# A decoder step on one core: the compressed-branch pages laid out by the launch code in the order of the first layer's operand

### What does this kernel compute?

```python
CMP_BLOCK, CMP_STRIDE = 32, 16        # PAGE_SIZE 128, N_KV_HEADS 4, HEAD_DIM 64, DEPTH 1

def compress(rows, pos, w1, w2):
    Bn, L = rows.shape[:2]
    n_cmp = (L - CMP_BLOCK) // CMP_STRIDE + 1
    idx = jnp.arange(n_cmp)[:, None] * CMP_STRIDE + jnp.arange(CMP_BLOCK)[None, :]
    blocks = rows[:, idx] + pos[:, None, :]
    flat = jnp.swapaxes(blocks, 2, 3).reshape(Bn, n_cmp, N_KV_HEADS, CMP_BLOCK * HEAD_DIM)
    return jax.nn.gelu(flat @ w1) @ w2

def compress_kv(cmp_rows, lp):
    kc = rms_norm(compress(cmp_rows[..., 0, :], lp['cmp_pos'][0], lp['cmp_w1'][0], lp['cmp_w2'][0]), lp['qk_norm'][1])
    vc = compress(cmp_rows[..., 1, :], lp['cmp_pos'][1], lp['cmp_w1'][1], lp['cmp_w2'][1])
    return kc, vc
...
    # cmp_pool: (N_PHYS = 160, DEPTH, PAGE_SIZE, N_KV_HEADS, 2, HEAD_DIM); page_table: (8, 16)
    past_cmp = cmp_pool[page_table, layer].reshape(Bn, P, N_KV_HEADS, 2, HEAD_DIM)
    kc, vc = compress_kv(jnp.concatenate([past_cmp.astype(cmp_new.dtype), cmp_new], axis=1), lp)
```

### What was edited?

The launch code makes a copy of the whole compressed-branch cache in which each page is a 128 x 512 array: the partition is (row parity, feature), the column is (key or value, head, row pair within a half block, half block). A page is now brought by one transfer of 128 rows of 2 KB. The first layer reads the page buffer directly, in runs of 8 columns per page. Page transposes and the copies behind them are left out for the eight sampled sequences; the prompt, whose rows the kernel itself computes, keeps 8 transposes and two copies. A load now waits for the second half of the products of the sequence two before. On ScalarE the move of the second half comes ahead of the key norm's square root. Buffer sizes in bytes of the pages stay; `cmp_xT` shrinks from 16 KB to 4 KB per partition.

```diff
@@ -445,10 +445,7 @@
     u = b % 2
     for j in range(odd, NPG, 2):
         r = eng.value_load(m.ptab[0:1, b * NPG + j:b * NPG + j + 1], min_val=0, max_val=N_PHYS - 1)
-        page = io["cache_kv_cmp"][bass.ds(r, 1)].rearrange("n l (p q) h k d -> q p (n l h k) d", q=2)
-        for r2 in range(2):
-            eng.dma_start(view(m.cmp_pages[u][(j % 2) * 64:(j % 2) * 64 + 64, j // 2, r2 * HD:], (P, 8), (1, HD)),
-                          page[r2]).then_inc(m.cmp_pages_in[odd][u], 16)
+        eng.dma_start(m.cmp_pages[u][:, j, :], io["cmp_turned"][bass.ds(r, 1)].rearrange("n p c -> p (n c)")).then_inc(m.cmp_pages_in[odd][u], 16)
 
 
 def compress_weights(sp, m, io):
@@ -472,16 +469,9 @@
 
 
     def __init__(self, s, m):
-        self.tiles = 8 if s < NB else 1
-        self.hb = 16 * self.tiles
+        self.tiles = 16 if s < NB else 2
+        self.hb = 8 * self.tiles
         self.blocks = self.hb - 1
-        self.groups = 2 * self.tiles
-        heads_before = 4 * sum(h < s for h in HEADS_IN)
-        first = 16 * s + heads_before
-        second = first + self.tiles + (4 if s in HEADS_IN else 0)
-        self.first = (first, second)
-        self.heads = first + self.tiles
-        self.end = second + self.tiles
         self.pages = m.cmp_pages[s % 2]
         if s < NB:
             self.kc = m.kc_s[:, s * 2 * NC_S:(s + 1) * 2 * NC_S]
@@ -490,13 +480,16 @@
             self.kc, self.vc = m.kc_p[:], m.vc_p[:]
 
 
+FROM_PROMPT = 4 * len(HEADS_IN)
+
+
 def phase_compress(nc, m, io):
 
     kv_flat = NKV * 2 * HD
     with ExitStack() as ctx:
         sb = lambda n, sh: ctx.enter_context(nc.sbuf_tensor(n, sh, F32))
         psm = lambda n, sh: ctx.enter_context(nc.psum_tensor(n, sh, F32))
-        xT, late, pre, gel = sb("cmp_xT", [P, 4 * 8 * P]), sb("cmp_late_half", [P, 512]), sb("cmp_pre", [P, 512]), sb("cmp_gelu", [P, 512])
+        xT, late, pre, gel = sb("cmp_xT", [P, 2, 512]), sb("cmp_late_half", [P, 512]), sb("cmp_pre", [P, 512]), sb("cmp_gelu", [P, 512])
         ksq, kinv = sb("cmp_ksq", [P, 2 * NC_S]), sb("cmp_kinv", [P, 2 * NC_S])
         posb = sb("cmp_posb", [P, 1])
         hw = sb("head_work", [P, NH, HD])
@@ -522,10 +515,10 @@
             m.store(sp, dram(io["s_kv_cmp"], 0, (kv_flat, NTS), (1, kv_flat)), m.proj[:NTS, 2, O_KV:O_KV + kv_flat])
             load_compress_pages(sp, m, io, 1, 0)
             for b in range(2, NB):
-                sp.wait_ge(turned, seqs[b - 2].end)
+                sp.wait_ge(halves, 2 * b - 2)
                 load_compress_pages(sp, m, io, b, 0)
             sp.wait_ge(m.p_cmp_out, 32)
-            sp.wait_ge(turned, seqs[NB - 2].end)
+            sp.wait_ge(halves, 2 * NB - 2)
             for r2 in range(2):
                 sp.dma_start(view(m.cmp_pages[0][:, 0, r2 * HD:], (P, 8), (1, HD)),
                              dram(io["p_kv_cmp"], r2 * 512, (1024, P), (HD, 8), (1, HD))).then_inc(m.p_pages_in, 16)
@@ -534,7 +527,7 @@
         def _(pool):
             for b in range(1, NB):
                 if b > 1:
-                    pool.wait_ge(turned, seqs[b - 2].end)
+                    pool.wait_ge(halves, 2 * b - 2)
                 load_compress_pages(pool, m, io, b, 1)
 
         @block.tensor
@@ -544,34 +537,34 @@
                     pe.wait_ge((stored_v, stored_a)[n % 2], (n - 4) // 2 + 1)
                 return tps[:, n % 4, :]
 
-            def turn(q, kv):
-                for g in range(q.tiles):
-                    out = bank(q.first[kv] + g)
-                    for c in range(4):
-                        h, j = divmod(4 * g + c, q.tiles)
-                        pair = q.pages[:, j, (h * 2 + kv) * P:(h * 2 + kv + 1) * P]
-                        mm = pe.transpose(out[:, c * P:(c + 1) * P], pair, m.const("by_pair"))
-                    mm.then_inc(turned, 1)
+            def turn_prompt(kv):
+
+                out = bank(FROM_PROMPT + kv)
+                for h in range(NKV):
+                    mm = pe.transpose(out[:, h * P:(h + 1) * P], m.cmp_pages[0][:, h // 2, (h % 2 * 2 + kv) * P:][:, :P], m.const("by_pair"))
+                mm.then_inc(turned, 1)
 
             def turn_heads(q, t):
                 r = ROWS[t]
                 pe.wait_ge(pairs_ready, t + 1)
                 for g in range(4):
-                    out = bank(q.heads + g)
+                    out = bank(4 * t + g)
                     for c in range(3):
                         mm = pe.transpose(out[:, c * P:c * P + r], view(hw[:r, 2 * (3 * g + c), :], (1, P)), m.const("ident")[:r, :r])
                     mm.then_inc(turned, 1)
 
             def half_blocks(s, q, kv):
-                done = q.first[kv] + q.tiles
-                pe.wait_ge(stored_v, (done + 1) // 2)
-                pe.wait_ge(stored_a, done // 2)
+                if s == PROMPT:
+                    pe.wait_ge((stored_v, stored_a)[kv], FROM_PROMPT // 2 + 1)
                 if s:
                     pe.wait_ge(summed, 2 * s - 1 + kv)
                 for rp in range(8):
-                    mov = view(xT[:, rp * 16:], (q.tiles * P, NKV), (P, q.tiles), (1, 16))
-                    mm = pe.matmul(view(zps[:, kv, :], (q.hb, NKV), (16, q.tiles), (1, 16)), m.w1[:, kv, rp, :], mov,
-                                   start=(rp == 0), stop=(rp == 7))
+                    if s == PROMPT:
+                        mov, out = view(xT[:, kv, rp * 16:], (P, NKV), (1, 16)), view(zps[:, kv, :], (16, NKV), (1, 16))
+                    else:
+                        mov = view(q.pages[:, 0, kv * 256 + rp * 8:], (64, NKV), (512, NPG), (1, 8))
+                        out = view(zps[:, kv, :], (q.hb, NKV), (8, NPG), (1, 8))
+                    mm = pe.matmul(out, m.w1[:, kv, rp, :], mov, start=(rp == 0), stop=(rp == 7))
                 mm.then_inc(halves, 1)
 
             def second_layer(s, q):
@@ -603,32 +596,30 @@
             for s, q in enumerate(seqs):
                 if s == PROMPT:
                     pe.wait_ge(m.p_pages_in, 32)
+                    turn_prompt(0)
+                    turn_prompt(1)
                 else:
                     for odd in range(2):
-                        pe.wait_ge(m.cmp_pages_in[odd][s % 2], (s // 2 + 1) * (16 * NPG))
-                turn(q, 0)
+                        pe.wait_ge(m.cmp_pages_in[odd][s % 2], (s // 2 + 1) * (8 * NPG))
                 half_blocks(s, q, 0)
                 if s:
                     second_layer(s - 1, seqs[s - 1])
                 if s in HEADS_IN:
                     turn_heads(q, HEADS_IN.index(s))
-                turn(q, 1)
+                half_blocks(s, q, 1)
                 if s:
                     key_sums(s - 1, seqs[s - 1])
-                half_blocks(s, q, 1)
             second_layer(NB, seqs[NB])
             key_sums(NB, seqs[NB])
 
-        def store_turned(eng, copy, q, kv, me, sem):
-            for g in range(q.tiles):
-                n = q.first[kv] + g
-                if n % 2 == me:
-                    eng.wait_ge(turned, n + 1)
-                    copy(xT[:, g * 512:(g + 1) * 512], tps[:, n % 4, :]).then_inc(sem, 1)
+        def store_prompt(eng, copy, me, sem):
+            n = FROM_PROMPT + me
+            eng.wait_ge(turned, n + 1)
+            copy(xT[:, me, :], tps[:, n % 4, :]).then_inc(sem, 1)
 
         def store_heads(eng, copy, q, t, me, sem):
             for g in range(4):
-                n = q.heads + g
+                n = 4 * t + g
                 if n % 2 == me:
                     eng.wait_ge(turned, n + 1)
                     copy(m.qkT[:, 3 * g:3 * g + 3, t * P:t * P + ROWS[t]], view(tps[:, n % 4, :], (P, 3), (1, ROWS[t]))).then_inc(sem, 1)
@@ -680,7 +671,7 @@
                 v.mark(dve.tensor_tensor(q, q, view(rstd[:r, t, :], (1, NQ), (0, HD)), ALU.mult))
                 v.link(dve.tensor_tensor(k, k, view(rstd[:r, t, NQ:], (NKV, 2), (1, NKV), (0, HD)), ALU.mult))
                 if t:
-                    dve.wait_ge(turned, seqs[HEADS_IN[t - 1]].heads + 4)
+                    dve.wait_ge(turned, 4 * t)
                 for p in range(2):
                     v.mark(dve.tensor_tensor(view(hw[:r, 8 * p, :], (HD, 2), (2 * HD, G), (1, HD)),
                                              view(m.proj[:r, t, O_Q + p * 512:], (G * HD, 2), (HD, G), (1, HD)),
@@ -692,7 +683,8 @@
             dve.wait_ge(pos_done, 1)
             dve.tensor_copy(posb[:], kps[:, 0:1]).then_inc(pos_ready, 1)
             for s, q in enumerate(seqs):
-                store_turned(dve, dve.tensor_copy, q, 0, 0, stored_v)
+                if s == PROMPT:
+                    store_prompt(dve, dve.tensor_copy, 0, stored_v)
                 if s == 1:
                     head_squares(0)
                 if s == 2:
@@ -702,7 +694,6 @@
                     keys(s - 1, seqs[s - 1])
                 if s in HEADS_IN:
                     store_heads(dve, dve.tensor_copy, q, HEADS_IN.index(s), 0, stored_v)
-                store_turned(dve, dve.tensor_copy, q, 1, 0, stored_v)
                 if s:
```

(12 more changed lines are left out.)

### Where does the old version spend its time?

One profiled execution on the slowest core, in us unless ns is written; L12 is line 12 of the kernel. 1 busy time (PEld: TensorE's weight loads), 2 busy tenths in 40 slices (PEclk: granted clock), 3 DMA queues, 4 the chain that ended last, 5 costly groups with the idle time before them and its releaser, 6 DMA issues. The chain is left out here.

```text
span 1819.6 us, 27837 instructions
## 1 busy us (share of the span) xinstructions
PE 1524.4 (84%) x9180; PEld 1203.5 (66%) x9180; DVE 1115.0 (61%) x1633; ACT 824.2 (45%) x1064; POOL 273.1 (15%) x359
## 2 busy tenths in 40 slices
PE   3799999998976987877705389969999999999997
PEld 2799998555655774555502267757877788788785
DVE  4243432455422575655698744277888788788788
ACT  4132321343442543444300433246677577678676
POOL 0100002434200005664260000000001001001000
PEclk9899999999975668998757689979999999999998
DMA  5944447999812629998300264249999999999996
GB/s 161 227 129 144 146 122 153 171 158 165 125 34 48 210 92 186 211 212 190 69 0 4 101 201 163 96 145 356 341 352 344 346 371 354 351 367 336 359 365 244
DMA packets 326053, 370.73 MB, mean 204 GB/s; under 512 B 194614, under 2 KB 228691, under 8 KB 315619
## 3 DMA queue, kind: packets, MB, share of 16 engines
q1 hardware_dynamic: 309138, 324.04, 59.0%
q0 software_dynamic: 15696, 45.64, 10.9%
q10 hardware_dynamic: 1152, 0.26, 0.1%
HBM read 361.79 MB, written 25.24 MB: 213 GB/s over the span
## 5 line engine op out<-in xcount | busy, mean ns | idle before, releaser
L154 DVE TENSOR_TENSOR w_low<-w_raw,w_high 128x2048 fp32r<-128x2048 f32 x212 | 484.0, 2290 | 134.3 <-ACT w_high L150 133.9
L150 ACT CAST w_high<-w_raw 128x2048 fp32r<-128x2048 f32 x212 | 404.4, 1911 | 197.2 <-PE ex_Y L161 63.0
L159 PE MATMUL ex_A<-w_high,ex_XT_high 128*128 128x512 f32 x512 | 205.8, 402 | 3.5 <-DVE ex_XT L2540 3.4
L160 PE MATMUL ex_A<-w_low,ex_XT_high 128*128 128x512 f32 x512 | 203.7, 398 | 0.0
L161 PE MATMUL ex_A<-w_high,ex_XT 128*128 128x512 f32 x512 | 203.5, 397 | 0.0
L159 PE MATMUL proj_acc<-w_in_high,hT_high 128*128 128x296 f32 x448 | 135.7, 303 | 15.5 <-DVE w_in_low L154 15.5
L450 POOL DMA_DIRECT2D cmp_pages<-in_cache_kv_cmp x128 | 87.3, 686 | 391.1 <-issue 391.1
L160 PE MATMUL proj_acc<-w_in_low,hT_high 128*128 128x296 f32 x448 | 135.8, 303 | 0.0
L161 PE MATMUL proj_acc<-w_in_high,hT_low 128*128 128x296 f32 x448 | 135.5, 302 | 0.0
L573 PE MATMUL cmp_zps<-cmp_xT,cmp_w1s 128*128 128x512 f32 (+1 forms) x288 | 119.2, 569 | 10.3 <-DVE cmp_xT L627 6.7
L154 DVE TENSOR_TENSOR w_in_low<-w_in_slot,w_in_high 128x1184 fp32r<-128x1184 f32 x56 | 76.5, 1390 | 83.6 <-ACT w_in_high L150 83.6
(11 more groups left out here) (521 smaller groups left out, 2711.9 us busy)
## 6 DMA issues: line engine op xcount, KB each, us to landing
w_raw<-in_expert_w SPq DMA_DIRECT2D x196, 1024.0 KB, 6.5
w_in_slot<-in_w_in SPq DMA_DIRECT2D x56, 592.0 KB, 4.8
cmp_pages<-in_cache_kv_cmp POOLq DMA_DIRECT2D x128, 128.0 KB, 7.8
cmp_pages<-in_cache_kv_cmp SPq DMA_DIRECT2D x128, 128.0 KB, 6.8
w_raw<-in_w_out SPq DMA_DIRECT2D x16, 1024.0 KB, 7.3
sel_k_rows<-in_cache_kv_sel POOLq DMA_DIRECT2D x64, 128.0 KB, 3.8
sel_k_rows<-in_cache_kv_sel SPq DMA_DIRECT2D x64, 128.0 KB
sel_v_rows<-in_cache_kv_sel SPq DMA_DIRECT2D x64, 128.0 KB, 3.7
```

The lines of the kernel that those rows point to most:

```text
L150: return copy(high.bitcast(F32R), x)
L154: return dve.tensor_tensor(low.bitcast(F32R), x, high, ALU.subtract)
L159: pe.matmul(out, r(a_high), r(b_high), start=start, stop=False)
L160: pe.matmul(out, r(a_high), r(b_low), start=False, stop=False)
```

### How fast was the old version?

| what | value |
|---|---|
| median of 3 runs | 1813.88 us (1813.74 to 1819.1) |
| the profiled execution | own time 1821.29 us, span 1819.6 us |
| TensorE matmul busy | 1524.4 us, 84% of the span |
| VectorE / ScalarE / GpSimd busy | 1115.0 / 824.2 / 273.1 us |
| moved by DMA | 370.73 MB, mean 204 GB/s |
| first-layer products, first to last start | 314.7 to 532.9 us |
| page transposes, first to last start | 308.8 to 528.5 us |
| first instruction of prompt attention on TensorE | 539.73 us |

### What was predicted before the run?

The prediction took TensorE as the limit where the change acts, with transfers close behind. Removing 66 us of transposes and 14 us of copy waits, less 15 us of new waits and 5 us for late pages, gave 1754 us, range 1738 to 1778.

### Did it help?

Run time went down by 2.5%.

The changed kernel takes 1772.16 us (median of 4 runs, 1767.51 to 1773.31) against 1816.49 us for the kernel before in the same comparison (1813.74 to 1819.53): a ratio of 0.9751, with a 95% interval of 0.9723 to 0.9778, so 40 to 50 us less. The profiled execution took 1767.51 us, its span is 1765.6 us.

The account below looks back on a forecast made before the run.

Parts of the forecast that it names:

- The main cause: Compression phase, TensorE's path: all but 8 of 520 transpose passes go, about 66 of 67.3 us, plus waits for copies.
- The allowance for late pages, 5 us: Compression phase: a load may start only when the sequence two before is finished; 5 us allowed for late pages.
- the forecast of 16.4: Compression phase: one sequence's period, the time a load has, was put at about 16.4 us.
- The new waits: Behind each sequence's second half: TensorE stands some 4 us in three sequences, 2.6 us in one, giving back 15 us.
- the sum, 66 + 14 - 15 - 5 = 60: Compression phase: transposes and copy waits removed, less new waits and late pages; 60 us gained, all on the path.
- its 14 us: TensorE's waits for the copies ahead of both matmul groups, removed by the change: about 14 us.
- the rate of the new loads: Page loads: 2 KB rows at 341 to 371 GB/s; 4.19 MB take 12 us, 15 with issue and landing.
- The feared way to a slower kernel: First-layer reads: runs of 8 at half speed would double 113.7 us of passes, time near 1869 us; slower 0.04.

### Why was the prediction right and where it was off?

It forecast 1754 us, 60 us less; measured were 1772 us, 44 us less. The direction and the cause held; the sum was too high by a term that it did not have. That the time still came so near is in part luck, as an allowance of 5 us that was not needed stood against the missing 15.9 us.

**The main cause held.** The kernel is faster because TensorE no longer turns the pages. The 520 transpose passes took 67.3 us of TensorE's time before and 8 of them 1.0 us after; they and the copies that they waited for were on TensorE's path through the compression phase, which fell from 230.9 to 182.2 us. With the transfers of the changed kernel made small again, in pieces of 256 bytes, the phase was still 31.3 us shorter than before. With large transfers alone, and transposes and copies left in, the time was the same (1.0005, interval 0.9981 to 1.0029). So the queues that moved 155 GB/s almost without a pause were busy and not the limit. At the new pace the pieces do matter: small ones cost 17.4 us of the phase, with 14.2 us of waits for pages.

**The allowance for late pages, 5 us, was not needed.** With rows of 2 KB the loads ran at 327 to 396 GB/s in their middle, and no first-layer pass waited for a page. A sequence took 15.95 us where nothing stood, near the forecast of 16.4.

**The new waits were sized well.** The forecast put 15 us of waiting on the chain of root, key norm and head work that VectorE and ScalarE work off ahead of the sum which the gelu needs; TensorE waited 13.6 us for the gelu in four sequences. Moving the sum ahead of that chain, with all work kept, took the phase from 182.2 to 158.3 us.

**The step that failed is the sum, 66 + 14 - 15 - 5 = 60.** It took off 66 us of transposes and 14 us of waits for their copies, and put on 15 us of new waits and 5 us for late pages. It charged the new waits at their length alone, and all passes that stay at the price they had beside dense transposes. But behind each of the four stands, of 2.27, 3.77, 3.77 and 3.74 us, TensorE ran a stretch at a granted clock of 0.50 to 0.54. Of TensorE's busy time, 207.8 us less 67.3 us of page transposes leave 140.5 us before; 157.4 us less 1.0 us leave 156.4 us after, for the same products. The missing term is these 15.9 us. With the four waits filled with useless products the same passes took 143.8 us, and the phase lost 11.7 us in spite of 13.2 us of added work. In one place the same 24 passes took 5.50 us at a granted clock of 0.50 (1.2 GHz) behind a stand of 3.77 us, and 2.96 us at 1.00 (2.4 GHz) when that stand was filled. Of the 3.3 us that remain, 1.8 us are the first-layer passes of the prompt's sequence at the end (7.3 us against 5.5), where TensorE waits 4.9 us for the copy of the prompt's transposes, behind the key norm, and then runs at 0.50; the rest is not assigned. The phase's busy time thus fell by 50.4 us and not 66, while its idle time rose by 1.7 us, from 23.1 to 24.8, and not by the 6 of the sum: 48.7 us together.

The Trainium skill, in "TensorE: Matmul & The Clock Gate" under "What's actually happening", says that the slow clock is the default and that activity releases it. The traces agree: 0.50 behind the stand, 1.00 behind the filled one.

The trace of before already held the price of a stand. Behind its one wait for a page, of 2.21 us, 32 transpose passes took 5.32 us at a mean clock of 0.68 (335.9 to 341.1 us); just ahead of it 16 of them took 1.91 us at 1.00, with the queues as busy (TensorE's timeline, 320 to 345 us):

```profile
321.71 1.91 PE L553 MATMUL cmp_tps<-cpack,cmp_pages 128*128 128x128 f32 x16
...
335.91 5.32 PE L553 MATMUL cmp_tps<-cpack,cmp_pages 128*128 128x128 f32 x32 [2.21 <-DMA cmp_pages<-in_cache_kv_cmp]
```

Two readings of the forecast were loose, by little. The rows behind its 14 us name 12.4 us of waits for copies. The slices of the expert stage, from which it took the rate of the new loads, reach down to 336 GB/s where it said 341, and hold rows of 8 KB beside those of 2 KB.

**The feared way to a slower kernel did not come.** The fear was that TensorE reads short runs of 8 elements at half speed. Out of the page buffer they cost it nothing: sixteen first-layer passes take 7.03 us at full clock, against 7.11 us from runs of 16.

**What stays open.** The phase shrank by 48.7 us between the two profiled executions, yet the medians differ by 44.3 us only; runs of one kernel lie up to 14 us apart, and where the 4 us went is not shown. The profiled pair differs by 4.5 us more ahead of the phase; the time of the kernel with large transfers alone does not show that gain, so it is not credited. The change also puts ScalarE's move of the second half ahead of the root; no run takes that apart. Why pieces of 256 bytes ran mostly at 212 to 236 GB/s into 128 partitions and mostly at 160 to 189 GB/s into 64 was not separated. The Trainium skill, in "SBUF — State Buffer" under "Can I just issue two DMAs to hit both halves?", says that only a transfer that spans all 128 partitions reaches all ports of the buffer; the two rates go the way that it says, but the source's order differed too.

### What carries over to other kernels?

Work that is taken off the busiest engine was also hiding something: before counting its time as gain, list what ran in its shadow, and see whether the chain behind each result still fits the work that is left. Where it does not fit, charge the stand and the passes behind it at the slow clock; here the second cost about as much as the first (12.6 and 13.6 us), and moving one short instruction ahead of a chain whose result was not needed yet won back 24 us of the phase. A queue that is busy all the time need not be the limit; but where the engine is to become faster, speed the queue up with it, as neither part gave the whole alone.

### What did the runs show of the hardware?

- Short stands left the clock alone: where the head transposes waited 0.64 us, their 12 passes took 1.53 us at a granted clock of 1.00, as long as in the filled kernel. Behind stands of 3.77 us they took 2.66 and 2.82 us, and the fall need not come at once: in one sequence the first 8 passes behind the stand still took 1.09 us at 1.00, and those after them ran at 0.52.
- Useless work made the kernel faster: with 13.2 us of products that nobody reads the ratio to the kernel before was 0.9673 (0.9637 to 0.971) and without them 0.9751 (0.9723 to 0.9778), each in its own comparison, as they kept the clock.
- The load of an activation table did not wait for the data: behind the root, the gelu's table was loaded at 360.50 us while the gelu's input was finished at 367.73 us, so the 1.28 us cost nothing there.
